# The up projection's evacuation in 1024-column passes, with the Silu behind the value half's centre passes

### What is the reference?

```python
D_FF, FFN_CONV, FFN_CONV_LEFT = 2816, 3, 1        # x: (16, 2048, 1024) float32

def depthwise_conv(x, w, b, left):
    k_width, s = w.shape[0], x.shape[1]
    xp = jnp.pad(x, ((0, 0), (left, k_width - 1 - left), (0, 0)))
    out = xp[:, 0:s] * w[0]
    for k in range(1, k_width):
        out = out + xp[:, k:k + s] * w[k]
    return out + b

def conv_glu_ffn(xn, w_up, ffn_conv_w, ffn_conv_b, w_down):
    u = depthwise_conv(xn @ w_up, ffn_conv_w, ffn_conv_b, FFN_CONV_LEFT)
    g, val = u[..., :D_FF], u[..., D_FF:]
    return (jax.nn.silu(g) * val) @ w_down

# in the layer
h = h + hybrid_mixer(rms_norm(h, ln_mix_g), ...)
h = h + conv_glu_ffn(rms_norm(h, ln_ffn_g), w_up, ffn_conv_w, ffn_conv_b, w_down)
out = rms_norm(h, final_norm_g)
```

### What was edited?

Each half is evacuated in two pieces of 1024 columns. ScalarE makes two centre passes, each over two banks, in place of one over four. VectorE makes four tap passes of 1023 or 1024 columns in place of two of 2047; the second of them reads the first two banks but also adds into column 1024, which the second centre pass writes. The Silu of the gate half is issued on ScalarE behind the value half's two centre passes (and in the program behind the value half's tap passes), where it stood ahead of the value half's centre pass.

```diff
                     acc = accg if part == 0 else accv
-                    u = PS[:, b0:b0 + 4, :].rearrange("p a b -> p (a b)")
-                    act(acc.rearrange("p (a b) -> p a b", a=4), PS[:, b0:b0 + 4, :], AF.Identity,
-                        bias=CST[:, C_FB + jj:C_FB + jj + 1], scale=fw(1))
-                    stt(acc[:, 1:T], u[:, 0:T - 1], fw(0), acc[:, 1:T], ALU.mult, ALU.add)
-                    stt(acc[:, 0:T - 1], u[:, 1:T], fw(2), acc[:, 0:T - 1], ALU.mult, ALU.add)
-                    if part == 0:
+                    uf = PS[:, b0:b0 + 4, :].rearrange("p a b -> p (a b)")
+                    for hh in range(2):
+                        act(acc[:, hh * 1024:(hh + 1) * 1024].rearrange("p (a b) -> p a b", a=2),
+                            PS[:, b0 + 2 * hh:b0 + 2 * hh + 2, :], AF.Identity,
+                            bias=CST[:, C_FB + jj:C_FB + jj + 1], scale=fw(1))
+                    stt(acc[:, 0:1023], uf[:, 1:1024], fw(2), acc[:, 0:1023], ALU.mult, ALU.add)
+                    stt(acc[:, 1:1025], uf[:, 0:1024], fw(0), acc[:, 1:1025], ALU.mult, ALU.add)
+                    stt(acc[:, 1023:T - 1], uf[:, 1024:T], fw(2), acc[:, 1023:T - 1], ALU.mult, ALU.add)
+                    stt(acc[:, 1025:T], uf[:, 1024:T - 1], fw(0), acc[:, 1025:T], ALU.mult, ALU.add)
+                    if part == 1:
                         act(sgl, accg, AF.Silu)
                 tt("dve", actT[:, j, :], sgl, accv, ALU.mult)
```

### What did one profiled run look like?

How to read it: one execution, slowest core, us unless ns; L and a number is a source line. 1 busy time by engine, 2 the same in 40 slices (tenths; PEclk the granted TensorE clock), 3 DMA queues, 4 the chain that set the end, 5 groups by cost and what they waited for, 6 DMA issues and landing times.

```text
span 2691.1 us, 27100 instructions; the slowest of 8 cores (2673.4 to 2691.1 us)
## 1 busy us (share of the span) xinstructions
PE 1949.6 (72%) x9056; PEld 814.6 (30%) x9056; DVE 1454.0 (54%) x1347; ACT 1357.5 (50%) x1578; POOL 280.7 (10%) x468
## 2 busy tenths in 40 slices
PE   4732378888567888879957323888875688888897
PEld 2410132222233333334434101222222233333343
DVE  2568744343464777742335687434344656777423
ACT  4668578888133333321155795787872333333211
POOL 1101210000401111110011112000013011111000
PEclk9875699999798999989978656999997899999899
DMA  6400000000247333363343000000003563333332
GB/s 163 81 0 4 20 1 8 8 1 1 73 155 94 34 34 32 32 100 113 110 138 68 2 12 10 1 16 1 1 1 92 154 79 33 35 36 32 82 110 102
DMA packets 128567, 139.11 MB, mean 52 GB/s; under 512 B 95792, under 2 KB 96304, under 8 KB 128304
## 3 DMA queue, kind: packets, MB, share of 16 engines
q0 software_dynamic: 103616, 47.07, 14.6%
q1 hardware_dynamic: 24816, 90.31, 10.6%
HBM read 148.76 MB, written 33.55 MB: 68 GB/s over the span
## 4 chain that ended last, share of the span: by engine, by line
PE 36%; ACT 24%; DVE 18%; issue 12%; DMA 6%; POOL 2%; SPq 0%; ACTq 0%; DVEq 0%; POOLq 0%
PE ps L426 34%; ACT sb L394 22%; DVE sb L408 14%; DMA sb<-out 3%; POOL sb L397 2%; PE ps L429 2%; DVE sb L397 2%; ACT L394 1%; DMA sb<-x 1%; ACT sb L412 1%; DVE sb L436 1%; DMA sb<-w_up 1%; DMA sb<-w_down 1%; DVE sb L432 1%; SPq L374 0%
## 5 line engine op out<-in xcount | busy, mean ns | idle before, releaser
L426 PE MATMUL ps<-sb 128*128 128x512 bf16 (+3 forms) x8160 | 1878.0, 381 | 508.2 <-ACT sb L394 275.9
L426 PEld LDWEIGHTS ps<-sb 128*128 128x128 bf16 (+1 forms) x8160 | 752.7, 99 | 1606.7 <-issue 894.2
L394 ACT ACTIVATE sb<-sb 128x1024 f32<-128x1024 f32 (+9 forms) x424 | 373.9, 891 | 720.8 <-DVE sb L408 373.5
L408 DVE SCALAR_TENSOR_TENSOR sb<-ps,sb 128x2047 f32<-128x2047 f32 (+1 forms) x304 | 506.5, 1674 | 238.9 <-ACT sb L394 219.5
L394 ACT ACTIVATE sb<-ps 128x1024 bf16<-128x1024 f32 (+1 forms) x544 | 516.7, 996 | 124.3 <-PE ps L426 123.9
L423 DVE RECIPROCAL sb<-ps 64x1024 f32<-64x1024 f32 x32 | 209.9, 6559 | 384.8 <-PE ps L426 384.8
L394 ACT ACTIVATE sb<-ps,sb 128x2048 f32<-128x2048 f32 (+1 forms) x152 | 246.3, 1655 | 168.6 <-PE ps L426 168.4
L397 POOL TENSOR_TENSOR sb<-sb 128x512 bf16<-128x512 bf16 (+4 forms) x272 | 157.1, 601 | 1225.0 <-PE ps L426 696.7
L408 DVE SCALAR_TENSOR_TENSOR sb<-sb 128x1024 bf16<-128x1024 f32 (+3 forms) x224 | 256.3, 1176 | 11.8 <-DVE sb L423 0.9
L429 PE MATMUL ps<-sb 128*128 128x128 bf16 (+1 forms) x896 | 80.8, 244 | 219.2 <-DVE sb L408 108.1
L397 DVE TENSOR_TENSOR sb<-ps,sb 128x128 f32<-128x128 f32 (+2 forms) x256 | 127.7, 551 | 203.9 <-DMA sb<-out 126.8
(11 more groups left out here) (18 smaller groups left out, 149.7 us busy)
## 6 DMA issues: line engine op xcount, KB each, us to landing
sb<-x SPq DMA_DIRECT2D x64, 512.0 KB, 5.3
out<-sb SPq DMA_DIRECT2D x64, 512.0 KB, 3.3
sb<-w_up POOLq DMA_DIRECT2D x88, 256.0 KB, 4.4
sb<-out SPq DMA_DIRECT2D x32, 512.0 KB, 4.3
sb<-w_down POOLq DMA_DIRECT2D x44, 256.0 KB, 10.1
sb<-w_in POOLq DMA_DIRECT2D x16, 360.0 KB, 18.7
sb<-w_o POOLq DMA_DIRECT2D x16, 256.0 KB, 22.0
sb<-cst SPq DMA_DIRECT2D x6, 512.0 KB, 4.5
```

Of the source, the lines that this page charges most:

```text
L394: P.add("act", lambda e: e.activation(out=o, in_=i, func=func, **kw), reads=rd, writes=wr)
L408: P.add("dve", lambda e: e.scalar_tensor_tensor(out=o, in0=a, scalar=s, in1=b, op0=op0, op1=op1), reads=rd, writes=[o])
L426: P.add("pe", lambda e: e.matmul(o, l, r, start=start, stop=stop), reads=[l, r], writes=[o])
```

### What were the times without the change?

| | us |
|---|---|
| time, median of 3 runs (2693.64 to 2696.48) | 2696.42 |
| profiled execution, span of its slowest core (core 0) | 2691.1 |
| spans of the eight cores | 2673.4 to 2691.1 |
| PE busy in that span | 1949.6 (72%) |
| DVE busy | 1454.0 (54%) |
| ACT busy | 1357.5 (50%) |
| POOL busy | 280.7 (10%) |

### What happened to the run time?

New time over old: 0.9685, so faster.

The kernel takes 2613.09 us (median of 4 runs) against 2696.45 us before: the ratio is 0.9685, with a 95% interval of 0.967 to 0.970, some 85 us less. The profiled execution's slowest core has a span of 2607.8 us, 83.3 us less than before.

A forecast was written before the change was run, and what follows sets the result against it. The prediction took the value half's 16.03 us loop to bound the up stage, then TensorE's 14.18 us; 44 steps x 1.84 = 81 us, taken as 79 off 2696.4, gave 2617 us, range 2602 to 2640.

The forecast's parts named there:

- TensorE's wait for free PSUM banks: Up stage: TensorE idles 1.85 us a step until VectorE's tap passes free the value banks; the wait should vanish.
- the prediction's loop: Up stage, value half: matmuls 7.09 us, Silu about 1.85, centre pass 2.04, tap passes 4.80, handovers 0.25, together 16.03 us.
- The three cuts: Value half's loop: centre pass starts at two full banks, Silu stands behind, two banks free some 2.7 us after last matmul.
- the floor: Up stage: TensorE's own 64 matmuls, 14.18 us, become the period of a step once the bank wait is gone.
- The prediction's main term: Up stage: 44 steps each lose 1.84 us, together 81 us.
- the prediction's 79 us: Whole kernel: 81 us lowered to 79 for the stages' first steps and shorter end, taken off 2696.4 us.
- about 1.3 us for a tap pass of 1024 columns: VectorE, up stage: eight such passes plus 2.3 us make 12.7 to 13.0 us per step, fitting into 14.18.
- the 1.11 assumed: ScalarE, up stage: about 1.11 us for each centre piece, four of them plus 1.91 making 6.4 us a step.
- The way to a slower kernel: TensorE without gaps granted a lower clock: a quarter of two stages at half clock loses 75 us, 2771 us; slower 0.03.

### Why was the prediction right in its time and wrong in its loop?

The prediction was 2617 us with a range of 2602 to 2640; measured were 2613.09 us. That the change would remove TensorE's wait for free PSUM banks was right; which loop had made that wait was wrong, and the time came out near partly by luck (see the sum below). The main cause of the gain is the place of the Silu: with the Silu alone moved and all passes left whole, the kernel took 2622.33 us, which is 72 of the 85 us. The pieces alone, with the Silu in its old place, made the kernel 15 us slower (2709.09 us). On top of the moved Silu they add the remaining 13 us.

**What set the step before.** The prediction took the loop to be the value half's: 7.09 us of matmuls, the Silu, the centre pass, the tap passes. Its sum of 16.03 us fits the measured step of 16.02, but it is not the loop that bound. The Silu does not read the value matmuls; it reads the gate half's taps. In the timeline of the kernel before, these are the value taps (end 1135.39) and the two lines between them and the Silu (start 1142.66), the product and the gate taps:

```profile
1130.59 4.80 DVE L408 SCALAR_TENSOR_TENSOR sb<-ps,sb 128x2047 f32<-128x2047 f32 x2 [4.11 <-ACT sb L394]
...
1135.50 2.29 DVE L397 TENSOR_TENSOR sb<-sb 128x2048 bf16<-128x2048 f32 x1
...
1137.71 4.80 DVE L408 SCALAR_TENSOR_TENSOR sb<-ps,sb 128x2047 f32<-128x2047 f32 x2
```

The loop is: value taps, product, gate taps, Silu, value centre pass, value taps. The product reads what the value taps wrote, the gate taps stand behind the product on VectorE, the Silu reads what the gate taps wrote, the value half's centre pass stands behind the Silu on ScalarE, and its taps add to what it wrote. From start to start that is 4.91 + 2.21 + 4.95 + 1.82 + 2.14 = 16.03 us, without one matmul. Product and gate taps together take 7.16 us from the product's start to the Silu's, which is nearly the 7.09 us of the matmuls that run beside them; so the two sums agree within 0.1 us, and the sum could not tell them apart. The releaser could: the Silu's idle time of 6.80 us was ended by VectorE, not by TensorE. With half of the product cut away, the step fell from 16.02 to 15.13 us and the kernel by 38 us; in the prediction's loop the product does not appear.

**The three cuts.** The prediction credited the change with three: an earlier first centre piece, the Silu out of the way, an earlier release of two banks. Only the second opens the loop. With the other two alone, ScalarE still held the value centre pieces behind a Silu that waited for all four gate taps, and a step took 16.46 us. Once the Silu is moved, the value half's matmuls, centre pass and taps do bind, at 14.28 us a step with a wait of 0.3 us on TensorE; there the earlier start and release are worth something, and the step falls to 13.81 us. Which of the two brings this was not tried.

**TensorE's own time.** The prediction took 14.18 us a step as the floor. It is 13.81 us: in a gap-free stream 64 matmuls come at 13.81 / 64 = 216 ns. The record of 32 matmuls that end in a wait is 7.07 us, which is 31 x 216 ns and a last matmul of 0.38 us; the step before, whose two halves each ended in a wait, paid for two such ends. The Trainium skill, "TensorE: Matmul & The Clock Gate", section "Wait — 56ns, not 53.3ns?", gives 215.7 ns from start to start for back-to-back matmuls of 512 columns; the trace agrees with its 216 ns.

**The sum.** The prediction's main term, 44 steps (22 in each of two sequences) of 1.84 us, together 81 us, was mis-sized for that reason: the steady step lost 2.21 us, 44 x 2.21 = 97 us. About 9 us of this did not arrive. On core 0 each stage takes longer than 22 steady steps, by 9.9 and 6.5 us before and 15.7 and 9.6 us after (the stages last 362.4 and 359.0 us before, 319.5 and 313.4 us after). TensorE's waits for the up weights rose from 9.7 to 14.0 us there, 4 us of the 9. The rest was not tried, but the traces show one thing that goes this way: early in each stage there is a stretch in which the granted clock is below 1.00, and only a step that does not wait for other engines pays for it in full. Before, between 2181 and 2197.5 us (granted clock 0.90), the 64 matmuls took 15.66 us in place of 14.18, and the step still took 16.03 us, because the wait behind them shrank from 1.85 to 0.36 us. After, between 2143 and 2160 us (0.90 as well), TensorE has no such wait. How much of the 9 us this makes up stays open. The two errors in size have opposite signs, and so the prediction's 79 us came out near the 83 to 85 us measured; that is luck, not a sum that was right.

**VectorE and ScalarE.** The estimate of about 1.3 us for a tap pass of 1024 columns was right: 1285 ns, 1.34 us from start to start. Eight of them and the product fit into the step, with VectorE busy 35.9 of 40 us. Two halves cost 2 x 1.28 = 2.56 us in place of one pass of 2.35, some 0.2 us more for each pass that is split. The Trainium skill, "VectorE: DVE Perf Modes", section "The TRN2 errata — SBUF-src ops pay a fixed extra latency per instruction", says that VectorE's operations with a source in SBUF are slower than specified by a fixed cost per instruction and not by a constant factor, so that many small tiles pay it many times. These two numbers agree in kind: a tap pass reads PSUM and SBUF, and the split costs more although the columns are as many. With the pieces alone and the Silu in its old place, the two sets of taps took 5.55 + 5.60 us of the loop from start to start in place of 4.91 + 4.95, which is 1.29 us more, while the first centre piece took 1.29 us in place of 2.14 for the whole pass, 0.85 us less: the step grew by 0.44 us, from 16.02 to 16.46. A centre piece took 1.20 us and not the 1.11 assumed; in the kernel after, where TensorE sets the step, that cost nothing.

**The clock.** The way to a slower kernel, a lower granted clock once TensorE has no gaps, did not come in the profiled execution: between 880 and 1080 us and between 2180 and 2380 us the granted clock was 1.00 on all eight cores, the 2.4 GHz level, with TensorE busy for 199 to 200 of 200 us.

### What carries over to other kernels?

When two candidate loops have the same sum, the sum decides nothing: look at what released each link, and check that each link reads what the one before it wrote, or stands behind it in the queue of the same engine. An operation that waits in an in-order queue holds back what stands behind it even if that is ready; here a Silu of 1.9 us that nobody needed yet held the value half's evacuation, and moving it by one place was worth 72 us. Splitting passes for an earlier start helped here only once the loop that it shortens was the one that set the pace (14.28 to 13.81 us a step); before that its fixed cost made the step longer (16.02 to 16.46 us).

### What did the runs show of the hardware?

The handovers are short and steady: in the kernel before, the Silu started 0.15 us after the last gate tap ended (1142.51 to 1142.66), and the matmuls 0.16 us after the last value tap (1135.39 to 1135.55). Stopping and restarting TensorE costs more in a step than the wait that is shown: with only the Silu moved, 64 matmuls read 13.97 us and were followed by a wait of 0.3 us, 14.28 us a step; with the whole change and no wait a step took 13.81 us, 0.47 us less.
